# Building the list of overflowing experts in two parts, inside the first expert's tiles, in a two-layer hybrid decoder kernel

## The edit

The list is built in two parts. `rank_overflow` stands behind the first unrolled tile of the first step and `list_overflow` behind the second; both stood, as one function, behind the last tile. The three entries are made at once by operations on 3x8 elements in place of a loop of three, the columns share one buffer with the list, and one conversion writes `ints`. There are 11 instructions where there were 18. The second expert's column is the constant 1, with no load from `ints`; later steps wait for the list and load the column as before.

```diff
-        column_f = area(A_GQ + 608, 12)
...
-        list_f, hits = area(A_GQ + 156, 8), area(A_GQ + 164, 8)
+        list_f, hits, over_iota = area(A_GQ + 156, 16), area(A_GQ + 320, 3, 8), area(A_GQ + 344, 8)
...
             def column_of(step):
-                return dve.value_load(ints[0:1, bass.ds(step + 8, 1)], min_val=0, max_val=15)
+                return dve.value_load(ints[0:1, bass.ds(step + 4, 1)], min_val=0, max_val=15)
...
-            def list_overflow():
+            def rank_overflow():
 
                 link(dve.tensor_scalar(places[:, :, 8:16], places[:, :, 0:8], float(P), None, ALU.subtract))
                 link(dve.tensor_tensor_scan(place8, ones[:, 0:8], over, 0.0, ALU.mult, ALU.add))
+                link(dve.tensor_tensor(over_iota, over, iota8, ALU.mult))
+                link(dve.memset(list_f[:, 15:16], 0.0))
                 link(dve.tensor_copy(list_f[:, 0:1], place8[:, 7:8]))
-                for j in range(3):
-                    link(dve.scalar_tensor_tensor(hits, place8, float(j + 1), over, ALU.is_equal, ALU.mult))
-                    link(dve.tensor_tensor(hits, hits, iota8, ALU.mult))
-                    link(dve.reduce_sum(list_f[:, j + 1:j + 2], hits, mybir.AxisListType.X))
-                link(dve.tensor_copy(ints[:, 0:4], list_f[:, 0:4]))
-                link(dve.tensor_copy(column_f[:, 0:8], iota8))
-                link(dve.memset(column_f[:, 8:12], 0.0))
-                link(dve.tensor_scalar(column_f[:, 8:11], list_f[:, 1:4], float(N_EXP), None, ALU.add))
-                link(dve.tensor_copy(ints[:, 8:20], column_f))
-                dve.sem_inc(list_ready, 1)
+                link(dve.tensor_copy(list_f[:, 4:12], iota8))
+
+            def list_overflow():
+
+                link(dve.tensor_tensor(hits, place8.unsqueeze(1).to_broadcast([P, 3, 8]),
+                                       iota8[:, 1:4].unsqueeze(2).to_broadcast([P, 3, 8]), ALU.is_equal))
+                link(dve.tensor_tensor(hits, hits, over_iota.unsqueeze(1).to_broadcast([P, 3, 8]), ALU.mult))
+                link(dve.reduce_sum(list_f[:, 1:4], hits, mybir.AxisListType.X))
+                link(dve.tensor_scalar(list_f[:, 12:15], list_f[:, 1:4], float(N_EXP), None, ALU.add))
+                dve.tensor_copy(ints[:, 0:16], list_f).then_inc(list_ready, 1)
...
                 for r in range(2):
                     tile(step, r, 0, r + 1, r == 1)
+                    if first and r == 0:
+                        rank_overflow()
+                    if first and r == 1:
+                        list_overflow()
                 with dve.Fori(1, (FT - 1) // 2) as q:
                     for r in range(2):
                         tile(step, r, q * 2, q * 2 + (1 + r), True)
                 if first:
-                    list_overflow()
-                column = column_of(step + 1)
+                    column = 1
+                else:
+                    dve.wait_ge(list_ready, 1)
+                    column = column_of(step + 1)
                 select(column, sel, chosen_f, sel_ready)
```

## What the kernel has to compute

```python
def moe_swiglu(h, router_w, w_gate, w_up, w_down):
    logits = (h @ router_w).astype(jnp.float32)
    top_val, top_idx = lax.top_k(logits, TOP_K)
    probs = jax.nn.softmax(top_val, axis=-1)
    combine = jnp.sum(jax.nn.one_hot(top_idx, N_EXPERTS, dtype=jnp.float32) * probs[..., None], axis=-2)
    out = jnp.zeros_like(h)
    for e in range(N_EXPERTS):
        out = out + combine[..., e:e + 1].astype(h.dtype) * swiglu(h, w_gate[e], w_up[e], w_down[e])
    return out
```

## Baseline

| what | value |
|---|---|
| median of 3 runs | 1834.94 us (1834.77 to 1836.99) |
| the profiled execution: its time, its span | 1838.37 us, 1836.6 us |
| busy share: TensorE, VectorE, ScalarE | 97%, 84%, 62% |
| chain that ended last | TensorE 55%, VectorE 2% |
| TensorE waits from 830 to 1830 us | three: 2.0, 1.9 and 1.5 us |
| VectorE, list of overflowing experts: 18 instructions | 937.91 to 941.21 us, one every 0.2 us |
| VectorE, selection for the second expert | starts at 942.45 us, behind 1.23 us of "issue" |
| same selection, second to third expert | starts at 1066.56 us, at once behind the tile |

### Its profile

One profiled execution on the slowest core, in us unless ns is written; L12 is line 12 of the kernel. 1 busy time (PEld: TensorE's weight loads), 2 busy tenths in 40 slices (PEclk: granted clock), 3 DMA queues, 4 the chain that ended last, 5 costly groups with the idle time before them and its releaser, 6 DMA issues.

```text
span 1836.6 us, 28741 instructions
## 1 busy us (share of the span) xinstructions
PE 1790.3 (97%) x10853; PEld 1580.8 (86%) x10854; DVE 1534.2 (84%) x1438; ACT 1134.2 (62%) x954; POOL 177.8 (10%) x159
## 2 busy tenths in 40 slices
PE   8999998999999999999999999999999999999997
PEld 7999996999979999988878888888888888888886
DVE  7898878999657677758889888898898888988986
ACT  5546465433354454657767777777777777777774
POOL 0394010000008700100000000000000000000000
PEclk9999999999999999999999999999999999999999
DMA  9744455899825333437979989989899899899992
GB/s 390 295 182 160 162 184 225 319 379 373 304 100 183 118 136 133 167 138 275 377 295 370 373 326 376 367 339 373 343 357 363 343 375 373 332 365 350 361 371 94
DMA packets 72666, 525.30 MB, mean 286 GB/s; under 512 B 8128, under 2 KB 8256, under 8 KB 8976
## 3 DMA queue, kind: packets, MB, share of 16 engines
q1 hardware_dynamic: 72432, 524.03, 75.2%
q0 software_dynamic: 160, 0.23, 0.0%
HBM read 523.17 MB, written 1.05 MB: 285 GB/s over the span
## 4 chain that ended last, share of the span: by engine, by line
PE 55%; DVE 2%; issue 0%; ACT 0%; DVEq 0%; ACTq 0%
PE bank L1769 33%; PE bank L1784 16%; PE bank L1804 2%; PE bank L1794 1%; PE bank L1470 1%; PE bank L1441 1%; PE bank L1824 0%; PE bank L1825 0%; DVE arena L1021 0%; PE bank L1734 0%; DVE arena L1025 0%; DVE arena L1144 0%; DVE w_lo L929 0%; DVE arena L1136 0%; DVE acts L1203 0%
## 5 line engine op out<-in xcount | busy, mean ns | idle before, releaser
L1203 DVE TENSOR_TENSOR w_lo<-raw,w_hi 128x2048 fp32r<-128x2048 f32 x224 | 510.2, 2292 | 81.9 <-ACT w_hi L788 81.8
L788 ACT ACTIVATE w_hi<-raw 128x2048 fp32r<-128x2048 f32 x224 | 428.6, 1917 | 97.0 <-PE bank L1784 70.4
L1470 PE MATMUL bank<-acts,w_hi 128*128 128x256 f32 x1888 | 336.3, 282 | 11.9 <-DVE acts L1192 5.5
L1769 PE MATMUL bank<-acts 128*128 128x512 f32 x1248 | 304.1, 392 | 0.0
L1470 PEld LDWEIGHTS bank<-acts,w_hi 128*128 128x128 f32 x1888 | 288.8, 190 | 16.9 <-DVE w_lo L929 9.7
L1769 PE MATMUL bank<-w_hi,acts 128*128 128x512 f32 x960 | 297.3, 391 | 0.0
L1203 DVE TENSOR_TENSOR acts<-raw,acts 128x2048 fp32r<-128x2048 f32 x112 | 256.3, 2289 | 23.5 <-ACT acts L788 23.5
L1769 PEld LDWEIGHTS bank<-acts 128*128 128x128 f32 x1248 | 231.3, 188 | 46.5
L1470 PE MATMUL bank<-acts,w_lo 128*128 128x256 f32 x944 | 264.0, 280 | 0.0
L788 ACT ACTIVATE acts<-raw 128x2048 fp32r<-128x2048 f32 x112 | 215.1, 1921 | 75.9 <-PE bank L1769 69.8
L1784 PE MATMUL bank<-w_hi,acts 128*128 128x512 f32 x832 | 256.1, 389 | 0.0
(11 more groups left out here) (244 smaller groups left out, 2266.8 us busy)
## 6 DMA issues: line engine op xcount, KB each, us to landing
raw<-in_experts SPq DMA_DIRECT2D x336, 1024.0 KB, 5.4
raw<-in_stream SPq DMA_DIRECT2D x161, 1024.0 KB, 6.5
arena<-in_x_t SPq DMA_DIRECT2D x2, 512.0 KB, 4.6
out_t<-arena SPq DMA_DIRECT2D x2, 512.0 KB, 2.6
arena<-in_c_row SPq DMA_DIRECT2D x1, 512.0 KB, 6.3
arena<-in_vecs SPq DMA_DIRECT2D x1, 224.0 KB, 7.0
arena<-in_glr_w POOLq DMA_DIRECT2D x2, 64.0 KB, 4.0
arena<-in_a POOLq DMA_DIRECT2D x2, 32.0 KB, 4.8
```

Source lines behind the costliest of these rows:

```text
L788: act.activation(expert_hi[s], raw[:, slot, :], ACT.Copy).then_inc(hi_written, 1)
L1203: dve.tensor_tensor(expert_lo[s], raw[:, slot, :], f32(expert_hi[s]), ALU.subtract).then_inc(raw_taken, 1)
L1470: mm = pe.matmul(out[:, c, :], w[:, 256 * k + P * c:256 * k + P * c + P], (hi if high else lo)[:, k, :], start=(k == 0 and n == 0 and c == 0),
L1769: mm = pe.matmul(bank[b][:, :], (xe_hi if high else xe_lo)[:, c:c + P], w[:, 512 * kk:512 * kk + 512], start=(half == 0 and kk == 0 and n ...
```

## Forecast, written ahead of the run

TensorE was taken as the bound in the expert stage, gapless except at the first expert's end. From 1834.94 us, 5.2 us regained and 0.2 us charged for the moved pieces gave 1829.9 us, range 1828.4 to 1832.4 us.

## Measured

The edit hardly moved the run time (-0.18%).

| what | before | after |
|---|---|---|
| median of 22 runs each | 1838.05 us (1832.42 to 1840.15) | 1834.45 us (1830.92 to 1837.80) |
| ratio after / before | | 0.9982, 95% interval 0.9976 to 0.9988 |
| the profiled execution: its time, its span | 1838.37 us, 1836.6 us | 1834.51 us, 1832.7 us |
| TensorE, waits in the expert stage | 1.5 and 1.9 us | none |
| TensorE, wait ahead of the last scatter | 2.0 us | 2.0 us |

The kernel is faster by 0.18%, which is 3.3 us of 1838.05, with an interval of 2.2 to 4.4 us. (The ratio is not that of the two medians, which differ by 3.6 us.) The median of before was 1834.94 us in the 3 runs that stood ahead of the prediction and is 1838.05 us in 22. The two profiled spans differ by 3.9 us.

A forecast was written before the change was run, and what follows sets the result against it.

The forecast's parts named there:

- The first expert's end will take what the second's takes, so 5.2 us come back there: Last transposes to second of the last two units: 11.9 us at the first expert becomes the second's 6.8 us, regaining 5.2.
- The forecast's 11.9 us: Old time at the first expert's end, last transposes to second of the last two units, read as 952.99 - 941.05.
- The selection can be written about 4.5 us earlier: First expert's end: without the list and with a constant column, VectorE writes the selection about 4.5 us earlier, before the gather.
- The moved pieces just fit into a slack of 1.2 us; 0.1 us charged for each: Behind the two unrolled tiles: list pieces of some 1.1 and 1.0 us about fit 1.2 us slack; 0.1 us charged each.
- Nothing behind it absorbs the gain, since TensorE stays fully busy until the last step: After the first expert's end: TensorE stays fully busy until the last step, so all 5.2 us reach the kernel's time.
- The starting point of the sum, 1834.94 us: Whole kernel before the change: 1834.94 us, from which 5.2 us were subtracted and to which 0.2 us were added.
- The way to a slower kernel, overrun in the two tiles at 3.7 us each: Two unrolled tiles: pieces overrun, TensorE waits about a microsecond each, slow matmuls follow; 2 x 3.7 us, ending at 1837 us.

## Afterwards

### Why the prediction was right in its cause and wrong in its time

The main cause of the gain: VectorE comes to the second expert's token selection 4.5 us sooner, measured against TensorE's own work, so TensorE no longer waits at the end of the first expert. The two waits were 1.5 us (for the selection that the gather needs) and 1.9 us (for the low part of the last activations). From start to start of the matmuls they cost 1.6 and 2.2 us, and a stretch at half clock behind them lost another 1.6 us. Together this was 5.4 us in each of two profiled executions of the old kernel, and none of it was left in the new one. Of the 5.4 us, 1.25 us were given back in the last scatter. That leaves 4.2 us in the traces, and the difference measured over 22 runs each is 3.3 us (2.2 to 4.4).

Most of the gain is not from the new place. With the new, shorter list and the constant column but all at the old place, the same stretch took 8.1 us, against 12.2 us in the old kernel and 6.75 us in the new one. So the shorter list and the constant column take away 4.1 us, about 1.24 us of VectorE's time each, and the new place takes away 1.35 us. That kernel had no slow stretch anywhere behind the first expert, so it kept the 1.25 us that the new kernel gives back in the last scatter. Over the expert stage it was 0.1 us behind the new kernel, and its time was the same (ratio to the old 0.9984 against 0.9982). Neither of the two parts was tried alone. (Of the 18 instructions of the old list, 17 compute and one only signals.)

- **The first expert's end will take what the second's takes, so 5.2 us come back there.** Right in kind, and 0.2 us too small: it went from 12.2 to 6.75 us, and the second expert's end takes 6.76 us. The forecast's 11.9 us ended at a weight load, 0.25 us ahead of the matmul that the other figure ends at.
- **The selection can be written about 4.5 us earlier.** Right against TensorE's work. By the clock of the two traces it starts 4.2 us earlier (942.45 and 938.24 us), as the trace of the new kernel runs 0.3 us later there.
- **The moved pieces just fit into a slack of 1.2 us; 0.1 us charged for each.** Right, and the charge was not needed. The pieces took 1.1 and 0.9 us, left 0.05 and 0.1 us to spare and did not hold TensorE up; with the whole list left out the expert stage was as long (971.3 against 971.35 us).
- **Nothing behind it absorbs the gain, since TensorE stays fully busy until the last step.** This step failed. TensorE has one more wait, 2.0 us ahead of the last scatter. In the old kernel no slow stretch follows it. In the new one the granted clock is 0.66 there, the matmuls start every 0.21 us in place of 0.12, and the end takes 1.25 us longer, in both of its profiled executions. It is not the moved list that does it: the slow stretch stood there with the list left out; with everything put 1.8 us later by eight extra matmuls in the first expert it was gone; with two extra matmuls in the place of that wait it was gone, and the kernel took 1833.5 us. So the wait is needed for it, and the moment of the wait decides whether it comes: it came where the scatter began 988.0 to 988.1 us behind the first matmul of the experts, and not at 989.4, 989.9 and 993.5 us. The gain of 5.4 us moved the end to a moment at which it comes. That the new moment is such a one was bad luck and could not be read from the old trace; that a wait stands there could be read from it.
- **The starting point of the sum, 1834.94 us.** This term failed too, and it alone was enough to put the time outside the range. It was the median of three runs, and in 22 the old kernel's median is 1838.05 us, 3.1 us above. The sum comes out as 1829.9 + 3.1 (the starting point) + 1.25 (the last scatter) - 0.2 (the charge) - 0.2 (12.2 for 11.9) = 1833.85 us, and 1834.45 us was measured, outside the range of 1828.4 to 1832.4 us. With the error of the starting point alone it is 1833.0 us, still outside; with the last scatter alone it is 1831.15 us, inside. The range of 4 us held an error of the difference, but hardly one of the level, as the old kernel alone spreads over 8 us. The traces show where executions differ: in eight of them the experts began between 826.8 and 830.0 us, ahead of any work of the list on VectorE, and what followed repeated within 0.05 us for the same kernel.
- **The way to a slower kernel, overrun in the two tiles at 3.7 us each.** It did not come; there is no wait of TensorE in either tile. Nor is a short wait always followed by slow matmuls: with the list at the old place the wait of 1.1 us cost 1.35 us in all, at full clock. No run shows the 3.7 us.

What stays open: the slow stretches were seen in one profiled execution of each variant and two each of the old and the new kernel. How often they come in the runs that were only timed is not known, and 4.2 against 3.3 us is within the interval. A slow stretch also stands ahead of the experts, around the router, in all eight traces. From the router's first matmul to that of the experts it took 12.5 and 11.0 us in the old kernel and 13.0 and 13.1 us in the new one. The change does not touch this work, and two traces each cannot say whether the difference is chance.

### What to carry to other kernels

When a rare computation stands between two pieces of the engine that the bound engine waits for, first make it short: here fewer, wider instructions and a constant in place of a load gave 4.1 of 5.4 us. Then look for a place where its results have slack and the helper engine's idle time comes back soon; here pieces of 1.1 and 0.9 us fitted into 1.2 us of slack each and cost nothing. Price a wait of TensorE with the slow matmuls that may stand behind it (3.4 us of waiting cost 5.4), and before counting a gain as whole look for the waits that are left further on: moving them in time can bring a slow stretch that was not there. For a gain of 0.2% predict the difference, and take the level only from as many runs as its spread needs. To measure so small a gain, compare in the traces the distance between two fixed points around the changed work: it repeated within 0.05 us.

### What the runs showed of the hardware

- A wait of TensorE of 2.01 us, between stretches of full work, was followed by a granted clock of 0.66 to 0.74 over 5 us (1.2 GHz for part of it) in the new kernel and in the one without a list, and by 1.00 in the old kernel, in the one with the list at the old place and in the one delayed by 1.8 us. A wait of 1.1 us was followed by 1.00. The Trainium skill, in "TensorE: Matmul & The Clock Gate", "What's actually happening", says of what the gate looks at that "it doesn't reset when your kernel starts". The case agrees as far as it goes: counted from the start of the execution, waits that ended at 1815.56 and 1817.86 us were followed by the slow clock and one that ended at 1816.85 us was not, and a shift of 1.8 us changed the outcome.
- Small operations of VectorE cost nearly the same whatever their width: 160 to 175 ns for 8 or 16 elements a partition, 173 to 184 ns for 24. Three operations on 24 elements and one on 8 replaced nine on 8. The Trainium skill, in "VectorE: DVE Perf Modes", in the section "The TRN2 errata — SBUF-src ops pay a fixed extra latency per instruction", gives (N + 151)/0.96 ns for an fp32 addition of 512 or 2048 elements. An estimate by it for 24 elements is 182 ns; the comparison and the multiplication of 24 elements in the trace took 173 and 184 ns, the one 5% less and the other 1% more.
- A load of a value that VectorE has just written, and that its next instruction needs, left it idle for 1.23 us. The load itself shows 0.55 us, and the register operations behind it end at 942.2 us, 0.2 us before the selection starts. The same load one expert later, of a value written long before, left no gap ahead of the selection.
